# The tail of an eight-core streaming-encoder kernel: where the sample's state is summed, when the fifteenth group's final norm runs, and in what order SyncE moves data

### What is the reference?

```python
h = rmsnorm(x, norm_g) * (1.0 + scale) + shift
z = h @ w_in                       # u | v | ga | q | f | i | gb
v = layernorm(v, ln_v_g, ln_v_b)
sp = einsum('gij,bnjgc->bnigc', Wm, vr) + b_sp
a_out = u * sp * silu(ga)
qf = silu(qb); fg = lb + (1 - lb) * sigmoid(fb); kf = 1 - fg; log_f = log(fg); vf = ib
o, S_fin = hgrn2_chunkwise(qf, kf, vf, log_f, S0, block)
  # per block: S = exp(b_last) * S + k_end^T v ; o = att @ v + q_dec @ S_start
b_out = rmsnorm(o, gnorm_g) * silu(gb)
x = x + gate * (concatenate([a_out, b_out]) @ w_out)
y = rmsnorm(x, g_final) * (1.0 + scale_f) + shift_f
```

### Which lines change?

It touches only what runs after the iterations. Five things are moved:

1. The sample's state sum is written to `SSM[n]`, where the carried state was loaded, and no longer to `ST[n]`. It waits for GpSimd's bf16 copy of that state in place of the `spo` store.
2. Group 14's final norm: the squares stand first on ScalarE, the root and the y steps stand among GpSimd's state copies, and `dve_fin` follows every second state step.
3. VectorE takes the sample's v statistics ahead of group 15's masks.
4. SyncE stores `spo` right behind the x loads of group 15. The sample's loads are reordered: states, w_out 0 to 3, `GATES`, key transposes, w_out 4 and 5, `GFS` and `SHFS`, w_out 6 and 7. At the end the sample's state and the four y tiles of group 15 are stored ahead of `vso`.
5. ScalarE casts w_out 4 to 7 before the squares of group 15's tiles 1 and 2 and before the sample's heads, and takes the first two exponentials of the sample ahead of group 15's heads. Single steps of the last prompt tiles change places on VectorE and GpSimd.

The diff, cut to its core:

```diff
@@ act_sq2
-            if q == NP - 1:
-                act.wait_ge(s_ms.sem, s_ms.done(q) + (0, 0, 4, 4)[t])
+            if q == NP - 1 and t == 3:
+                act.wait_ge(s_ms.sem, s_ms.done(NP))
@@ act_osq
-            act.wait_ge(s_ss2.sem, s_ss2.at(p - 1, 1))
+            act.wait_ge(s_ss2.sem, s_ss2.at(p - 1, 2))
@@ dve_st
-            dve.wait_ge(d_smp.sem, 64)
-            dve.wait_ge(d_spo.sem, 16 * NSEQ)
-            dve.wait_ge(s_so.sem, NSEQ)
-            nc.vector.tensor_tensor(ST[n][:], b, SSM[n], ALU.add)._wait_ge(s_ds.sem, s_ds.at(p, n)).then_inc(s_st8.sem, 1)
+            dve.wait_ge(s_sbf.sem, s_sbf.at(p, n))
+            nc.vector.tensor_tensor(SSM[n], b, SSM[n], ALU.add)._wait_ge(s_ds.sem, s_ds.at(p, n)).then_inc(s_st8.sem, 1)
@@ dve_tail
-        for h in range(4):
-            dve_att(dve, p, h)
         dve_bn(dve, g, 0)
         dve_nb(dve, g)
+        for h in range(4):
+            dve_att(dve, p, h)
         for n in range(8):
             dve_st(dve, p, n)
+            if n % 2:
+                dve_fin(dve, q, n // 2)
@@ dve_tail, its end
+        dve_fin(dve, p, 2)
         dve_xr(dve, g, 0)
         dve_xr(dve, g, 1)
-        dve_fin(dve, p, 2)
         dve_fin(dve, p, 3)
+        dve_vf(dve, g)
         dve_fin(dve, g, 0)
-        dve_vf(dve, g)
@@ pool_so
-                pool.wait_ge(s_sbf.sem, s_sbf.at(p, n))
-                nc.gpsimd.tensor_tensor(SSM[n], ST[n][:], DEC[:, p % 2, n, :].unsqueeze(2).broadcast_to([128, 4, 128]), ALU.mult)._wait_ge(
+                pool.wait_ge(s_dec.sem, s_dec.done(p))
+                nc.gpsimd.tensor_tensor(SSM[n], SSM[n], DEC[:, p % 2, n, :].unsqueeze(2).broadcast_to([128, 4, 128]), ALU.mult)._wait_ge(
@@ sp_program
         sp_x(sp, NP - 1)
+        sp.wait_ge(s_so.sem, NSEQ)
+        sp.dma_start(out=spo[NSEQ - 1].rearrange("h d v -> d h v"), in_=ST[0][:]).then_inc(d_spo.sem, 16)
```

More of the change, by code:

```diff
@@ L805, in act_tail @@
         g, p, q = NP, NP - 1, NP - 2
+        for t in range(4):
+            act_sq2(act, q, t)
         act_f(act, g, 0)
@@ L841, in act_tail @@
         act_e(act, g, 3)
-        act_sq2(act, p, 0)
         for k in range(4):
             act_wos(act, k)
+        act_sq2(act, p, 0)
+        for k in range(4, 8):
+            act_wos(act, k)
         act_sq2(act, p, 1)
+        act_sq2(act, p, 2)
         for h in (0, 2):
@@ L852, in act_tail @@
             act_re(act, g, h + 1)
-        act_sq2(act, p, 2)
-        for k in range(4, 8):
-            act_wos(act, k)
         act_sq2(act, p, 3)
```

77 lines of the change are left out of this document (30 added, 47 removed).

### What does the profiler show before the change?

How to read it: one execution, slowest core, us unless ns; L and a number is a source line. 1 busy time by engine, 2 the same in 40 slices (tenths; PEclk the granted TensorE clock), 3 DMA queues, 4 the chain that set the end, 5 groups by cost and what they waited for, 6 DMA issues and landing times.

```text
span 1462.7 us, 21478 instructions; the slowest of 8 cores (1452.9 to 1462.7 us)
## 1 busy us (share of the span) xinstructions
PE 1243.2 (85%) x6786; PEld 572.2 (39%) x6786; DVE 1061.4 (73%) x1527; ACT 695.5 (48%) x1193; POOL 760.1 (52%) x565
## 2 busy tenths in 40 slices
PE   2486785989998998999898989998989998998631
PEld 0232232444444443444444444444444444444310
DVE  1545557696869688978788888969697979676524
ACT  3043443555554555455555355555554554644422
POOL 0126303465656565647465565646565756555522
PEclk9698987999999999999999999999999999998665
DMA  9794557334333555262515643534236453331362
GB/s 290 217 286 122 174 187 226 84 131 108 130 87 136 132 200 120 83 147 85 155 47 128 211 152 80 144 101 127 77 137 173 159 130 130 62 115 31 106 171 78
DMA packets 157729, 199.63 MB, mean 136 GB/s; under 512 B 107306, under 2 KB 111402, under 8 KB 156596
## 3 DMA queue, kind: packets, MB, share of 16 engines
q1 hardware_dynamic: 157308, 197.16, 46.4%
q10 hardware_dynamic: 312, 1.10, 0.2%
HBM read 137.35 MB, written 35.45 MB: 118 GB/s over the span
## 4 chain that ended last, share of the span: by engine, by line
PE 52%; DVE 21%; DMA 9%; issue 9%; POOL 5%; ACT 2%; SPq 1%; DVEq 0%; ACTq 0%; POOLq 0%
PE bank L271 52%; DVE XU L954 5%; DVE X L1006 3%; DMA WOG<-w_ada 2%; POOL X L1324 2%; DVE E L1082 2%; DVE ST L1048 1%; DVE SG L1056 1%; DVE KI L1068 1%; DVE MIXB L1100 1%; DMA X<-w_in 1%; DVE KT L1099 1%; POOL RSTD L1295 1%; DVE ATT L1017 1%; DVE XU L962 1%
## 5 line engine op out<-in xcount | busy, mean ns | idle before, releaser
L271 PE MATMUL bank<-HT,Win 128*128 128x512 bf16 (+1 forms) x2720 | 624.9, 381 | 35.4 <-DVE SG L1056 11.1
L271 PEld LDWEIGHTS bank<-HT,Win 128*128 128x128 bf16 x2720 | 249.2, 101 | 324.0 <-issue 72.4
L271 PE MATMUL bank<-Win,HT 128*128 128x512 bf16 (+1 forms) x1040 | 251.9, 398 | 19.2 <-DMA HT<-XU 16.2
L1343 POOL TENSOR_TENSOR SBF<-ST,DEC 128x512 bf16<-128x512 f32 x124 | 183.0, 1478 | 61.3 <-DVE ST L1048 55.2
L1324 POOL TENSOR_TENSOR X<-X,SHF 128x1024 f32<-128x1024 f32 x64 | 165.9, 2602 | 77.8 <-DVE X L1006 77.8
L1048 DVE SCALAR_TENSOR_TENSOR ST<-ST,DEC,bank 128x128 f32<-128x128 f32 x496 | 138.7, 340 | 72.0 <-PE bank L271 69.8
L1364 POOL TENSOR_TENSOR MIXA<-SG,KI 128x512 bf16<-128x512 f32 (+1 forms) x68 | 104.3, 1537 | 135.3 <-DVE KI L1068 135.3
L271 PEld LDWEIGHTS bank<-Win,HT 128*128 128x128 bf16 (+1 forms) x1040 | 104.8, 102 | 145.6 <-issue 43.1
L271 PE MATMUL bank<-WOG,MIXA 128*128 128x512 bf16 x512 | 129.7, 392 | 20.7 <-DVE WOG L996 15.6
L1375 POOL TENSOR_TENSOR KI<-TH,EI 128x512 bf16<-128x512 f32 (+1 forms) x68 | 92.0, 1353 | 89.7 <-ACT EI L702 85.5
L954 DVE SCALAR_TENSOR_TENSOR XU<-XU,RSTD,GB 128x1024 f32<-128x1024 f32 x64 | 112.6, 1759 | 20.6 <-POOL RSTD L1295 14.7
(11 more groups left out here) (142 smaller groups left out, 1596.9 us busy)
## 6 DMA issues: line engine op xcount, KB each, us to landing
X<-xp SPq DMA_DIRECT2D x64, 512.0 KB, 7.1
yp<-X SPq DMA_DIRECT2D x64, 512.0 KB, 2.7
XU<-xp SPq DMA_DIRECT2D x63, 512.0 KB, 5.8
XU<-w_out SPq DMA_DIRECT2D x24, 512.0 KB, 4.4
X<-w_ada SPq DMA_DIRECT2D x8, 1024.0 KB, 8.4
X<-w_adaf SPq DMA_DIRECT2D x8, 1024.0 KB, 6.9
X<-w_in SPq DMA_DIRECT2D x6, 1024.0 KB, 14.6
WOG<-w_in SPq DMA_DIRECT2D x5, 1024.0 KB, 15.8
```

The source lines that it names most:

```text
L271: return nc.tensor.matmul(out, lhsT, rhs, start=start, stop=True, skip_group_check=True)
L1343: nc.gpsimd.tensor_tensor(SBF[:, n, :, :], S[:], dec.unsqueeze(2).broadcast_to([128, 4, 128]), ALU.mult).then_inc(s_sbf.sem, 1)
```

### How fast was the old version?

| | us |
|---|---|
| three runs | 1467.02, 1577.45, 1464.7 |
| median | 1467.02 |
| profiled execution | 1464.38 |
| its span on the slowest core (1) | 1462.7 |
| spans of the other seven | 1452.9 to 1461.1 |

### What was predicted before the run?

A full queue of transfers, starting only after group 14's last y, bounds the tail. Earlier queue start 12.2, end 10.9 and work beside the loads 9.4 give 32.5 us off the 1467.02 median: 1434.5 us, range 1426 to 1449.

### Faster or slower?

Run time went down by 2.5%.

The changed kernel takes 1430.72 us (median of 4 runs, 1425.83 to 1485.57) against 1467.75 for the kernel before: a ratio of 0.975, 95% interval 0.9719 to 0.9781, or 2.5% less. Run again later it was 1428.48 against 1464.56, 0.9738 (0.9704 to 0.9773). The profiled execution took 1428.97 us. Its slowest core is now core 5, where before it was core 1.

A forecast was written before the change was run, and what follows sets the result against it.

The forecast's parts named there:

- The likeliest case: In the tail after the last prompt group's products, w_out is the gate: 1434.5 us, own range 1428 to 1440; chance 0.60.
- Step 1: Start of the state steps: statistics ahead of the masks bring the first state step from 1344.60 to 1341.9, 2.7 us gained.
- Step 2: Group 14's final norm, GpSimd serial: last y ends at 1367.5 against 1379.7, 12.2 us earlier.
- the good case: Group 15's normalised heads (MIXB) end near 1373.
- the late one: Scans alternate with y on the path VectorE and GpSimd share, so group 15's MIXB ends near 1380, as before.
- Step 3: SyncE's load queue: first x issue at 1368.0, last w_out lands at 1399.8, key transposes at about 1391, 18 us earlier.
- (b): Broadcasts hide in the load queue: w_out 7 lands at 1395, the key transposes are the gate, 1427 us; chance 0.12.
- Step 4: w_out 7 gates through ScalarE's cast and squares; the sample's output product ends at 1416.0, where it was 1437.6.
- Step 5: From the end of the sample's output product to the end of the span: 14.2 us, before 25.1; end at 1430.2.
- (c): VectorE and GpSimd's shared path takes gain back: last y at 1371, 11 us less gain, 1445 us; chance 0.23.
- (d): Key transposes, not spo, hold the sample's state sum and land no earlier than 1405: 1452 us; chance 0.03.
- (e): Slower than before through SyncE's in-order wait for KI and MIXB, with w_out 4 to 7 behind it: 1470 us; chance 0.02.

The follow-up runs named there:

- the kernel with the loads first: Changed kernel with the sample's states, w_out 0 to 5 and GATES issued between group 14's y stores, GFS and SHFS last: 1424.66 us, ratio 0.9725.
- the kernel with the shortest tail: Changed kernel with u and two spatial steps ahead of group 14's last fin, and states, w_out 0 to 3, GATES between its y stores: 1424.27 us, ratio 0.9701.

### Why was the prediction right, and where it was not?

The forecast was 1434.5 us and 32.5 us gained; measured are 1430.7 and 35.3 in the tail (36.8 between the two profiled cores). The likeliest case was the right one, within its own range. The misses cancel only in small part: the two large ones both made the kernel faster than forecast. By steps, on the profiled cores, counted from the start of the sample's v product (1334.25 on core 1 before, 1335.63 on core 5 after):

**Step 1, right in its mechanism, low in size.** The first state step went from 10.35 to 6.40: 3.95 us, forecast 2.7. From the start of the statistics to TensorE's next f product it took 3.6 us, forecast 4.4: NB took 0.15 us, at 1339.41, and not 0.99 as before, when it started 0.06 us behind a copy of GpSimd (1.03 us from 1340.69 on). The other 0.4 us are TensorE's: after 1.94 us of idle time eight f matmuls took 0.39 us, after the 5.50 of before 0.58, and the state product behind them 0.40 in place of 0.60.

**Step 2, right in its mechanism, low in size.** Group 14's last y ends at 30.5, where it ended at 45.4: 14.9 us, forecast 12.2. Of the 2.7 us, 1.25 are step 1's; the rest is that the first y did not wait for the third fin but ran ahead of it, at 1351.62. From there GpSimd took 14.5 us to the last y, forecast 14.8: two of its short steps (L1330, L1341) took 2.02 in place of 1.04 beside a fin, as the sum had it. What I had not priced is VectorE's side. Two fins took 3.3 us, and the [128x64] scans and what stands between them slipped in one by one between y steps, the second scan in 2.47 us, so that u came only at 1366.41 and TensorE idled 8.99 us. MIXB ended at 43.1, between the good case (38.8) and the late one that the forecast took (45.8), and the last KI at 44.8 (forecast 48.8). On six of the eight cores SyncE issued the transposes within 0.1 us of that KI. So SyncE had no slack there in the median; the queue did, since it was full and landed them only 9.1 us behind their issue. No run shows what an earlier issue alone would have given. With fewer bytes in front they landed 6.1 us behind it (the kernel with the loads first), and the kernel with the shortest tail has its last KI 6.2 us earlier, at 38.7. By the Trainium skill (SBUF — State Buffer, Who interferes with whom) the loser waits for the whole instruction of the other; the trace agrees, with 3.29 us for a 1.28 us fin issued just behind a y of 2.34 us.

**Step 3, right.** From first x issue to last w_out landing: 32.2 us, forecast 31.8. The order of the loads did not matter for it: the kernel with the old load order ends at the same place within 0.9 us, which also shows that the 5 us of rival (b) were not to be had. The state product behind the transposes was forecast at 56.8 behind the v start and came at 56.3 on the profiled core, 54.4 in the median. The claim on `spo` needs a correction: I read the 24.29 us in the earlier trace rows as the store's, but moved alone it is worth nothing, since the transposes came only 2 us ahead of it, and the new place of the sum is worth nothing once the store is early. The 21.3 us that the change gives besides the norm lie in three stretches, read from the kernel with the norm late against the one before: 4.6 us in an earlier state product, 7.4 between it and the end of the sample's product, 9.3 in the end part. Taken away one by one, the order of the loads (3.5), the early casts (2.9) and the end (about 7) sum to about 14: gates that stand close behind each other hide one another, so the rest is not split by these runs. Of the `spo` store it is shown only that it is not enough by itself.

**Step 4, right about the gate, too high by 3.1 us.** "So w_out 7 becomes the gate" holds on the profiled core and in the median, by 2.6 us (1.6 when run again). But the transposes stand right behind it, and where w_out is taken away they hold the end at 32.8 us behind themselves. The sum has TensorE wait 4 us and then run at low clock through the sample's product. From the last cast's start to the end of the product it is 13.1 us, forecast 16.2, and 2.4 of these 3.1 us are one term, "Sample output product 6.0". It took 3.6, since the granted clock was back at 1.00 by then (1.02 us for four matmuls at 1408.31). A duration taken from a stretch with 5.71 us of idle time in front was used in a stretch that has 2.30 ahead of product 7 and none ahead of the sample's product. The rest is an addition: the terms from the cast to product 7 (1.0, two squares at 1.04 and 0.2, 0.9) make 4.4 us, not the 5.1 between 1399.8 and 1404.9, and measured are 4.15. Product 7 took 3.4 (forecast 3.5), the last heads 1.9 (forecast 1.6).

**Step 5, right but for 1.2 us.** 15.4 us, forecast 14.2, from 25.1. The term that was mis-sized is "sums 1.4": the first half's sum, L1109, takes 2.33 us beside y(15,2), which VectorE's own fin releases at that moment, and the second half's stands behind it, so the sums end 3.4 us behind the product. Fin beside y(15,3), forecast 2.4 + 1.1, took 3.35, and the store and its landing 3.2 (forecast 3.9). The trace of the old end gives back 8.0 of the 9.7 us between 25.1 and 15.4.

```profile
1411.52 2.33 DVE L1109 TENSOR_TENSOR XU<-XU 64x512 f32<-64x512 f32 x1
...
1418.32 3.35 DVE L999 SCALAR_TENSOR_TENSOR XU<-XU,RST,Win 64x1024 f32<-64x1024 f32 x1 [0.44 <-POOL RST L1303]
```

```profile
1410.97 2.34 POOL L1311 TENSOR_TENSOR X<-X,SHF 128x1024 f32<-128x1024 f32 x1 [4.46 <-DVE X L999]
```

The misses sum to 2.7 (steps 1 and 2) - 0.4 (step 3) + 3.1 (step 4) - 1.2 (step 5) = 4.2, and 32.5 + 4.2 = 36.7, which is the difference of the two profiled cores, 36.8, within rounding.

Of the rivals, (b) had half of it: the transposes are almost as late as w_out, but for another reason than hidden broadcasts. (c) was right that fins lose to y steps and wrong in the price, since its last y at 1371 and its end of 18.7 us did not come. (d) is excluded by the state product at 54.4, (e) by the result.

Steps 4 and 5 also hide each other. In the changed kernel and most experiments the cores are of two kinds, which differ by TensorE's granted clock in the sample's output product. On six cores of the changed kernel it is 1.00, the product takes 3.6 us and the end part 15.3 to 15.5. On cores 4 and 7 the clock is 0.73 and 0.74, the product takes 4.9 and the end part 14.2. In other runs the second kind has 5.3 and 13.7. Core 4:

```profile
1403.51 1.89 PE L271 MATMUL bank<-Win,MIXA 128*64 128x512 bf16 x4
```

```profile
1407.44 1.63 DVE L1109 TENSOR_TENSOR XU<-XU 64x512 f32<-64x512 f32 x1
```

The product and the end part together are 18.9 to 19.2 us on all eight cores. On cores 4 and 5 alike L1109 ends 0.5 us behind the end of y(15,2): it takes 2.33 us where it starts 0.55 us behind that step's start, and 1.63 where it starts 1.26 behind it. So up to 1.7 us of a slower product cost nothing, and of the 2.4 us that step 4 had too much, only part could have reached the end.

What stays open: why the clock is back on six cores and not on two. TensorE had idled 1.3 to 4.2 us ahead of product 7 on the six, and 4.10 and 2.08 on the two. The statistics ahead of the masks were not run alone, nor was the late `spo` store with all else changed.

### What carries over to other kernels?

A wait that the chain names may hide a second one that ends 2 us earlier, as the 24.29 us for `spo` hid that for the transposes: move the named cause alone before giving it the credit. While the queue was full, its last load landed within 0.9 us of the same time in either order, so order a full queue by who needs what, and put what waits for a computation where the queue would not run dry. A fixed distance from one event to the end, equal on all cores, tells the gate: 32.8 us behind the transposes in three kernels, and a spread of 33.8 to 38.0 where another gate sits in front.

### What did the runs show of the chip?

- A small instruction of VectorE can pay for a large one of GpSimd. A [128x64] scan took 2.47 us at 1363.81 beside a y step and 0.24 alone (two in 0.47 at 1378.69). In the other direction a state copy of GpSimd, 1.04 us, took 1.95 to 2.02 beside a fin.
- The time that SyncE takes to issue a transfer is no property of the transfer: four w_out loads took 7.98 us at 1372.70, behind the x loads, and two took 1.03 at 1387.09. Moving the broadcasts out from in front of w_out, whose slow issues had looked like a cost, left the last cast within 0.9 us.
- Four x loads whose places a store must first leave took 13.53 us to issue with these stores behind large loads, against 3.24. In the median it did not delay the transposes behind them.
- TensorE's granted clock was 0.53 in the window from 1370, with 8.98 us busy, right behind 8.99 us of idle time at 1366.77, and 0.98 in the window from 1380, which has 4.24 us busy. The same four matmuls of the sample's output product took 1.02 us on core 5 of the changed kernel and 1.89 on its core 4, and 1.88 before.
